# Second layer of a two-layer trunk: 82 of 128 weight half units multiplied as high and low parts, ScalarE making half the convolution's products

### Which function is being tuned?

```python
h = rms_norm(x, norm_g[1]) * (1 + scale) + shift
def conv_mixer(h, w_in, dw, dw_b, ln_g, ln_b, w_out):      # the second layer, D = 2048
    a, g, z = jnp.split(h @ w_in, 3, axis=-1)
    u = a * jax.nn.sigmoid(g)
    u = depthwise_conv(u, dw, taps=31) + dw_b              # along the tokens, per channel
    y = jax.nn.silu(layer_norm(u, ln_g, ln_b)) * jax.nn.silu(z)
    return y @ w_out
x = x + gate * out                                          # then a final rms_norm
```

### Which lines change?

82 half units of the second layer on the latent cores, 40 on the context core, are split as in the first layer. On both kinds these are units 70 to 75 and 120 to 131, both halves of each, and units 114 and 115; on the latent cores also both halves of units 110 to 113 and the first half of units 76 to 109. The activations get high and low parts too (`h_hi`, `h_lo`, `y2_hi`, `y2_lo`). In each four channel tiles, tiles 1 and 3 get their products from ScalarE, one activation per tap into a buffer of its own, `products_s`; VectorE still sums them. Some buffers move, the last bias is read later, and gate rows are made five units later.

```diff
+H_GROUPS = (2, 3, 0, 1)
+SCALAR_TILES = (1, 3)
...
-LATE += [(52, "gate1", 0), (53, "gate1", 1), (54, "gate1", 2), (55, "gate1", 3)]
+LATE += [(57, "gate1", 0), (58, "gate1", 1), (59, "gate1", 2), (60, "gate1", 3)]
+def split_halves(kd):
+    both = list(range(U_GLU)) + list(range(U_GLU + 2, U_GLU + 8)) + list(range(U_P + 4, W_UNITS))
+    both += list(range(U_P - (2 if kd.ctx else 6), U_P))
+    one = [] if kd.ctx else list(range(U_GLU + 8, U_P - 6))
+    return sorted([2 * u + part for u in both for part in range(2)] + [2 * u for u in one])
...
-        def direct(n):
-            return n >= 2 * U_GLU
+        def direct(kd, n):
+            return n not in CUT[kd]
...
# ScalarE
+            for i, g in enumerate(H_GROUPS):
+                feed(U_GLU + 3 + i)
+                act.wait_ge(h1_full, g + 1)
+                act.activation(h_hi[:, 4 * g:4 * g + 4], h1[:, 4 * g:4 * g + 4], ACT.Copy).then_inc(h1h_ready, 1)
+            feed(U_GLU + 12)
...
+            def tap_products(f):
+                n = f // 4 * len(SCALAR_TILES) + SCALAR_TILES.index(f % 4)
+                if n:
+                    act.wait_ge(products_used, n)
+                rows = products_s[:, 0:kd.out * TAPS].rearrange("p (b a) -> p b a", a=TAPS)
+                for a in range(TAPS):
+                    c, t = PC_TAPS + f * TAPS + a, kd.before - TAPS // 2 + a
+                    last = act.activation(rows[:, :, a], uT[:, f, t:t + kd.out], ACT.Copy, scale=par[:, c:c + 1])
+                last.then_inc(products_ready, 1)
             for j in range(4):
+                u = U_GLU + 8 * (j + 1)
                 tanh_of(C_GLU + 2 * j + 1, 4 + j)
                 store_u(j)
+                feed(u + 6)
+                tap_products(4 * j + SCALAR_TILES[0])
+                feed(u + 8)
+                tap_products(4 * j + SCALAR_TILES[1])
+                feed(min(u + 12, U_P - 6))
             for j in range(3):
+                if j == 2:
+                    feed(U_P - 2)
                 tanh_of(C_CZ + j, 8 + j)
+            feed(U_P)
...
+            for g in range(1, 4):
+                act.wait_ge(y2_ready, g + 1)
+                act.activation(y2_hi[:, 4 * g:4 * g + 4, 0:kd.out], y2T[:, 4 * g:4 * g + 4, 0:kd.out], ACT.Copy)\
+                    .then_inc(y2h_ready, 1)
+                feed(U_P + 4 * g + 4)
...
# VectorE
-            feed(U_CZ)
+            for i, g in enumerate(H_GROUPS):
+                feed(U_GLU + 3 + i)
+                dve.wait_ge(h1h_ready, i + 1)
+                dve.tensor_tensor(h_lo[:, 4 * g:4 * g + 4], h1[:, 4 * g:4 * g + 4],
+                                  h_hi[:, 4 * g:4 * g + 4].bitcast(F32), ALU.subtract).then_inc(h1_ready, 1)
+            feed(U_GLU + 12)
...
+                by_scalar = f % 4 in SCALAR_TILES
+                if by_scalar:
+                    n = f // 4 * len(SCALAR_TILES) + SCALAR_TILES.index(f % 4)
+                    dve.wait_ge(products_ready, n + 1)
+                    dve.tensor_reduce(convT[:, f, 0:out], rows, mybir.AxisListType.X, ALU.add).then_inc(products_used, 1)
+                else:
+                    dve.drain()
+                    dve.tensor_tensor(rows, moved, taps.unsqueeze(1).broadcast_to([P, out, TAPS]), ALU.mult)
+                    dve.drain()
+                    dve.tensor_reduce(convT[:, f, 0:out], rows, mybir.AxisListType.X, ALU.add)
...
-            u_after, z_after = ((0, 3, 6, 9), (11, 13, 14)) if kd.ctx else ((0, 4, 8, 12), (14, 15, 16))
-            for f in range(KT + 1):
-                if f in u_after:
-                    glu(u_after.index(f))
-                if f in z_after:
-                    i = z_after.index(f)
-                    silu_gate(C_CZ + i, 8 + i, z_gate[:, i * N:(i + 1) * N])
-                if f < KT:
-                    conv_tile(f)
+            for f in range(KT):
+                if f in (0, 3, 7, 11):
+                    glu((f + 1) // 4)
+                conv_tile(f)
+                u = U_GLU + 8 * (f // 4 + 1)
+                feed(min(u + (6, 8, 12, 12)[f % 4], U_P - 6))
+            for i in range(3):
+                if i == 2:
+                    feed(U_P - 2)
+                silu_gate(C_CZ + i, 8 + i, z_gate[:, i * N:(i + 1) * N])
+            feed(U_P)
```

More of the change, by code:

```diff
@@ L112 @@
 LATE += [(47, "var", 0), (48, "zt", 0), (48, "zt", 1), (49, "zt", 2), (50, "zt", 3)]
-LATE += [(52, "gate1", 0), (53, "gate1", 1), (54, "gate1", 2), (55, "gate1", 3)]
+LATE += [(57, "gate1", 0), (58, "gate1", 1), (59, "gate1", 2), (60, "gate1", 3)]
[4 more added lines that the diff above has]
+    return sorted([2 * u + part for u in both for part in range(2)] + [2 * u for u in one])
+CUT = {kd: split_halves(kd) for kd in (C_KIND, L_KIND)}
 def side_uses(kd):
@@ L166, in hybrid_trunk @@
         convT = sb("conv_t", [P, KT, P])
+        area = ExitStack()
+        products_s = sb("products_s", [P, P * TAPS], F32, area)
+        area.close()
         qT = sb("q_t", [P, HEADS, P])
@@ L172, in hybrid_trunk @@
         bias = sb("bias", [P, B_HEADS, KEYS])
-        xs = sb("x_seq", [P, 2, D])
-        x, gate = xs[:, 0], xs[:, 1]
+        x = sb("x_rows", [P, D])
+        area = ExitStack()
+        h_lo = sb("h_lo", [P, KT, P], F32R, area)
+        area.close()
+        gate = sb("gate", [P, D])
+        xs = (x, gate)
         area = ExitStack()
         h1 = sb("h1", [P, KT, P], F32, area)
+        area.close()
+        area = ExitStack()
+        fing = sb("final_g", [P, D], F32, area)
         area.close()
@@ L188, in hybrid_trunk @@
         area = ExitStack()
-        fing = sb("final_g", [P, D], F32, area)
+        h_hi = sb("h_hi", [P, KT, P], F32R, area)
         area.close()
@@ L198, in hybrid_trunk @@
         uT = sb("u_t", [P, KT, C_KIND.columns], F32, area)
+        area.close()
+        area = ExitStack()
+        y2_hi = sb("y2_hi", [P, KT, P], F32R, area)
+        y2_lo = sb("y2_lo", [P, KT, P], F32R, area)
         area.close()
@@ L258, in hybrid_trunk, with split_before, hi_slot, hi_freed @@
         x_done = sem("x_updated"); h1_full = sem("h1_full")
-        u_done = sem("u_done"); ut_ready = sem("u_t_ready"); conv_done = sem("conv_done"); zeroed = sem("zeroed")
+        u_done = sem("u_done"); ut_ready = sem("u_t_ready"); products_ready = sem("products_ready"); products_used = sem("products_used"); conv_done = sem("conv_done"); zeroed = sem("zeroed")
         centred = sem("centred"); var_in = sem("squares_of_conv"); squares_in = sem("squares_summed"); ln_full = sem("ln_full"); lt_ready = sem("ln_tanh_ready")
         y2_ready = sem("y2_ready")
+        h1h_ready = sem("h1_hi_ready"); h1_ready = sem("h1_lo_ready"); y2h_ready = sem("y2_hi_ready"); y2l_ready = sem("y2_lo_ready")
         weighted = sem("weighted"); fin_rstd = sem("final_rstd_ready")
         fin_act = sem("final_done_by_scalar"); fin_dve = sem("final_done_by_vector"); y_sent = sem("y_sent")
-        def direct(n):
-            return n >= 2 * U_GLU
[L269 to L273, removed]
+        def direct(kd, n):
+            return n not in CUT[kd]
+        def split_before(kd, n):
+            return sum(i < n for i in CUT[kd])
+        def hi_slot(kd, n):
+            return split_before(kd, n) % SPLIT
         def half_used(n):
             return n + 1
[L279 to L285, removed]
+        def hi_freed(kd, n):
+            cut = split_before(kd, n)
+            return CUT[kd][cut - SPLIT] if cut >= SPLIT else None
+        def wait_lo(e, kd, n):
+            e.wait_ge(lo_ready, split_before(kd, n + 1))
         def half_of(buffer, i, n):
@@ L357, in sync_program @@
             if not kd.ctx:
-                sp.dma_start(xs[:, 1], x_seq[P:]).then_inc(xs_in[1], 16)
+                sp.dma_start(gate[:], x_seq[P:]).then_inc(xs_in[1], 16)
             feed(4)
@@ L374, in sync_program @@
             sp.dma_start(gate_bias[0:P:REP], bias_rows[1]).then_inc(gb_in, 16)
-            feed(U_GLU + 4)
-            sp.wait_ge(w_used, half_used(2 * U_GLU - 1))
+            feed(U_P + 7)
+            sp.wait_ge(w_used, half_used(2 * U_P - 1))
             sp.dma_start(fing[:], final_g.broadcast_to([P, D])).then_inc(fg_in, 16)
@@ L435, in tokens_of @@
                     return seq_hi[:, t, kt], seq_lo[:, t, kt]
-                return y_hi[:, kt], y_lo[:, kt]
+                if c < C_GLU:
+                    return y_hi[:, kt], y_lo[:, kt]
+                if c < C_P:
+                    return h_hi[:, kt], h_lo[:, kt]
+                return y2_hi[:, kt, 0:kd.out], y2_lo[:, kt, 0:kd.out]
             def pair(u):
@@ L442, in pair @@
                     n = 2 * u + part
-                    wait_lo(pe, n)
+                    wait_lo(pe, kd, n)
                     pe.wait_ge(h_ready, n + 1)
@@ L446, in pair @@
                         cols = slice(c * N, (c + 1) * N)
-                        wh, wl = w_hi[:, hi_slot(n), cols], half_of(w_lo, W_LOADS[u], n)[:, cols]
```

(47 more changed lines are left out.)

### Where does the old version spend its time?

How to read it: one execution, slowest core, us unless ns; L and a number is a source line. 1 busy time by engine, 2 the same in 40 slices (tenths; PEclk the granted TensorE clock), 3 DMA queues, 4 the chain that set the end, 5 groups by cost and what they waited for, 6 DMA issues and landing times.

```text
span 692.7 us, 7405 instructions; the slowest of 8 cores (618.8 to 693.2 us)
## 1 busy us (share of the span) xinstructions
PE 634.6 (92%) x2758; PEld 372.4 (54%) x2758; DVE 392.2 (57%) x543; ACT 227.0 (33%) x350; POOL 2.7 (0%) x6
## 2 busy tenths in 40 slices
PE   0788888899999999889999997999999999989994
PEld 0455545588875667556666664544444444434331
DVE  1134324597777776775766665304988988362103
ACT  2231212454427755556656643100000010160002
POOL 0000000000000000000000000000000000000001
PEclk9999989999999999999999999999999999999998
DMA  7999999999999999999999999999988888969911
GB/s 227 422 413 422 419 411 419 422 420 419 377 421 419 388 422 423 420 397 317 338 334 339 345 415 404 418 421 420 308 294 306 284 285 308 305 244 423 409 53 41
DMA packets 34620, 247.20 MB, mean 357 GB/s; under 512 B 4016, under 2 KB 4016, under 8 KB 4880
## 3 DMA queue, kind: packets, MB, share of 16 engines
q1 hardware_dynamic: 34576, 246.64, 91.2%
HBM read 245.92 MB, written 0.70 MB: 356 GB/s over the span
## 4 chain that ended last, share of the span: by engine, by line
PE 81%; DMA 10%; DVE 3%; ACT 1%; issue 1%; SPq 1%; DVEq 1%; ACTq 0%
PE acc L489 32%; PE acc L494 9%; PE acc L496 9%; PE vec_acc L425 9%; PE acc L495 8%; DMA w_raw<-in_mods 8%; PE acc L451 2%; DMA w_raw<-in_weights 2%; PE side L601 2%; DVE w_lo L966 2%; PE side L621 2%; PE acc L452 1%; PE acc L453 1%; PE side L528 1%; PE side L515 1%
## 5 line engine op out<-in xcount | busy, mean ns | idle before, releaser
L966 DVE TENSOR_TENSOR w_lo<-w_raw,w_hi 128x1024 fp32r<-128x1024 f32 x136 | 160.6, 1222 | 57.4 <-ACT w_hi L727 53.4
L489 PE MATMUL acc<-w_raw,h 128*128 128x512 f32 x384 | 166.0, 593 | 0.0
L727 ACT ACTIVATE w_hi<-w_raw 128x1024 fp32r<-128x1024 f32 x136 | 136.7, 1050 | 60.2 <-DMA w_raw<-in_weights 50.2
L489 PEld LDWEIGHTS acc<-w_raw,h 128*128 128x128 f32 x384 | 72.5, 190 | 88.4 <-issue 88.0
L425 PE MATMUL vec_acc<-w_raw,cond_cols 128*32 128x512 f32 x672 | 87.0, 618 | 29.6 <-DMA w_raw<-in_mods 29.1
L494 PE MATMUL acc<-w_hi,seq_hi 128*128 128x512 f32 x224 | 92.7, 414 | 3.3 <-DVE w_lo L966 3.3
L496 PE MATMUL acc<-w_hi,seq_lo 128*128 128x512 f32 x224 | 88.7, 396 | 0.0
L495 PE MATMUL acc<-w_lo,seq_hi 128*128 128x512 f32 x224 | 88.3, 394 | 0.0
L494 PEld LDWEIGHTS acc<-w_hi,seq_hi 128*128 128x128 f32 x224 | 42.4, 189 | 30.1 <-issue 11.4
L489 PE MATMUL acc<-w_raw,y_t 128*86 128x512 f32 x128 | 56.1, 593 | 1.4 <-issue 1.4
L1221 DVE TENSOR_TENSOR products<-u_t,params 128x2666 f32<-128x2666 f32 x16 | 47.0, 2937 | 15.9 <-ACTq L898 14.3
(11 more groups left out here) (143 smaller groups left out, 521.2 us busy)
## 6 DMA issues: line engine op xcount, KB each, us to landing
w_raw<-in_weights SPq DMA_DIRECT2D x132, 1024.0 KB, 9.1
w_raw<-in_ada_w SPq DMA_DIRECT2D x64, 1024.0 KB, 9.2
w_raw<-in_mods SPq DMA_DIRECT2D x32, 1024.0 KB, 13.0
x_seq<-in_x_seq SPq DMA_DIRECT2D x2, 1024.0 KB, 6.1
bias<-in_biases SPq DMA_DIRECT2D x1, 1536.0 KB, 12.4
final_g<-in_final_g SPq DMA_DIRECT2D x1, 1024.0 KB, 13.8
cache_k_rows<-in_cache_k SPq DMA_DIRECT2D x1, 640.0 KB, 11.5
v<-in_cache_v SPq DMA_DIRECT2D x1, 640.0 KB, 12.8
```

The lines of the kernel that those rows point to most:

```text
L489: end = pe.matmul(out, rows, half_of(raw, W_LOADS[u], n)[:, cols], start=(kt == 0), stop=(kt == KT - 1))
L727: act.activation(w_hi[:, hi_slot(n)], half_of(raw, i, n), ACT.Copy).then_inc(hi_ready, 1)
L966: dve.tensor_tensor(half_of(w_lo, i, n), half_of(raw, i, n), w_hi[:, hi_slot(n)].bitcast(F32), ALU.subtract).then_inc(lo_ready, 1)
```

### How long did it take before?

| | context core 0 | latent core 6 |
|---|---|---|
| span, us | 693.2 | 692.7 |
| mean granted TensorE clock | 0.949 | 0.981 |
| TensorE busy in 440 to 600 us | 20.0 of every 20 until about 576 | 20.0 of every 20 |
| VectorE busy in 480 to 580 us, per 20 us | 19.3 to 19.5 | 17.2 to 19.5 |
| last sum of the convolution starts | 597.94 | 591.48 |
| mean over channels on TensorE starts (last quarter) | 599.01 | 603.28 |
| TensorE's wait for that sum (L672) | 24.1 | 0 |
| product of one tile (L1221), mean | 4.29 | 2.94 |

### What happened to the run time?

Change in run time: +0.72%.

The changed kernel takes 702.96 us (median of five runs, 700.07 to 705.42) against 697.5 us (five runs, 694.63 to 698.81) before: ratio 1.0072, 95% interval 1.0041 to 1.0104. It is slower by 0.7%. Times and ratios in this document are taken over executions in which no die ran at a clearly lower clock than the other. The profiled execution took 702.96 us.

The account below looks back on a forecast made before the run. VectorE was to limit the convolution: 29 us per four tiles, 30 to 31 with hand-overs. Latent cores: 693 + 6 - 8 = 691 us; taking 4 off the 697.5 median gave 693.5 us, range 683 to 712.

Parts of the forecast that it names:

- likeliest case: Whole kernel: 693.5 us, faster by over 0.5% with chance 0.47.
- slow side: ScalarE in the convolution: taps every 0.36 us, 37 us per four tiles, kernel about 715 us; slower by over 0.5%: 0.28.
- the period: Time per four channel tiles of the convolution: VectorE's 29 us plus waits between engines, some 30 to 31 us.
- hand-overs: Waits inside each four tiles, products for their one buffer and high parts behind products: a few us added.
- The convolution: Latent cores' middle stage: VectorE becomes the limit, and it ends near 597 us instead of 592.
- Behind the last sum: After the convolution: four split units, 11 us, then the channel mean near 609 us instead of 603.3.
- The start: Start of the second layer: twelve split halves save 4 us, so the first convolution starts at about 474 us.
- The last product: End of the latent cores: 24 split halves save 8.3 us, as transfers had slack there.
- The tap products: ScalarE's 62 products per four tiles in the convolution: 0.25 us a tap, 15.5 us in all.
- The context core: Sheds eight products of 4.29 us from VectorE, ends well below and stops mattering; it had lost 24.1 us waiting.

### Why was the prediction wrong?

The measured 702.96 us lay inside the range of 683 to 712, but the likeliest case was 693.5 and faster, and the kernel became slower by 0.7%. That the range held it was luck: its slow side was argued from tap products at 0.36 us each, which did not come.

- **Main cause.** The split halves among the convolution's tiles closed a ring through three engines. ScalarE works in program order and held the high parts of units 84 and 85 (and their like later on) behind the 31 tap products of the second tile; TensorE had to pass these units before it transposed the next `u`; and ScalarE's next products needed that `u`. One turn took 31.7 or 33.4 us for four tiles, where TensorE alone had taken 28.4, although no engine was busy for more than 29.5 of the 33.4. With only every second of these halves split, a turn still took 31 us and the kernel 701.0 us; with that same work and the halves prepared two units earlier it took 27.05 us and the kernel 686.7 us. With all the halves and the earlier preparation from the first store on, the kernel took 697.7 us, level with the kernel before; with units 76 to 113 direct, 686.1 us.
- **The step that failed: the period.** The prediction had VectorE as the limit at 29 us per four tiles and added "a few us" of hand-overs, 30 to 31 in all. The load was sized well: VectorE was busy for 28.6 us. The hand-overs were not a small addition to the fullest engine but a loop of their own, and two links of it were left out: TensorE's two units, 6.5 us or 8.1 with a lowered clock, and its transposes. Over three periods on core 6 the mean was 32.8 us ((573.64 - 475.15) / 3). At the full clock the ring's 31.7 is near the figure forecast, for another reason: VectorE was not what limited. Taking four of its eight low parts away, 4.6 us, together with four high parts on ScalarE, brought the later periods from 31.7 to 31.05 us where the clock was full in both. With the ring opened and all halves kept, the periods fell to 30.4 us with VectorE busy for 28.6 of them. (TensorE's forecast 25.8 us per four tiles should read 25.6, 28.4 less eight times 0.35; nothing hangs on it.)

The stages of core 6, each as its change against the kernel before:

| stage, us | forecast | measured |
|---|---|---|
| second layer's start to the first store | -4 | -4.2 |
| first store to the last sum | +9 | +13.1 |
| last sum to the channel mean | +0.7 | +3.5 |
| channel mean to the last product | 0 | -1.3 |
| last product | -8.3 | -6.4 |
| tail behind TensorE | 0 | +1.4 |
| second layer in all | about -2 | +6.1 |

- **The convolution** missed by 4.1 us, of which 3.4 are the lowered clock in two of its periods. In the profile of the kernel before the clock stays at 1.00 all through this stage, and TensorE never waits in it.
- **Behind the last sum** 3.5 us were added where 0.7 was allowed: ScalarE made the eight high parts of units 110 to 113 only when the convolution was done, and TensorE waited 2.4 us for the first low part. That is program order again, on the other side of the same stage.
- **The start** saved what was forecast. That the first store of core 6 stands only 2.1 us earlier in the profile comes from a second layer that started 2.2 us later; no run shows why, and it varies by ten us between profiles of kernels with the same first layer.
- **The last product** saved 6.4 us on core 6, where its first unit ran at the lower clock (5.33 us instead of 3.64), and 8.1 on cores 2 and 4. With units 76 to 113 direct, what is left of the change makes the kernel 1.75% faster, and the second layer 9 to 11 us shorter on the latent cores.
- **The tap products** were estimated at 0.25 us each and measure 0.257. The page "ScalarE: Activation LUTs" of the Trainium skill, section "What ACT_TABLE_LOAD costs", gives 186 ns + 0.833 ns an element, 93 ns more for a pointer operand and an overlap of 93 ns; as an estimate from that page 86 elements with one such operand repeat every 258 ns, and the trace agrees (257 ns). Its parts do not fit here: one record lasts 444 ns where those figures give 351, and neighbours overlap by 187 ns. The way to a slower kernel that the prediction named, taps at 0.36 us, did not happen. It named the right place, ScalarE between two stores, with the wrong reason.
- **The context core** did what was said: its wait of 24.1 us for the convolution is gone and it ends at 655.6 us, which the metric doesn't see.

### What carries over to other kernels?

Before work is moved onto an idle engine, follow one datum round: which of its instructions stand behind that work in its program, who waits for them, and whether that engine's next input depends on the waiter. If it does, the sum of the links is a lower bound of the period, beside the busy time of each engine; shares of busy time show none of it, the chain of waits shows it as a pattern that repeats. The cure is order, not less work: prepare what the next engine needs before the long block, by as much as the slots allow, but not ahead of an instruction that opens the next stage.

### What was not expected of the hardware?

A short wait of TensorE can cost more than its length. After its wait of 2.79 us for a low part the starts of its split matmuls of 512 columns are 0.43 us apart from 500.29 us on, and 0.23 again from 504.55 us. The granted clock of these windows, core 6 of the changed kernel (columns: window, length, busy time and count of TensorE, its weight loads, VectorE, ScalarE and GpSimd, granted clock, share and GB/s of DMA):

```profile
499.00:502.00 3.00, 2.50 (x7) 2.01 (x8) 3.00 (x4) 2.42 (x4) 0.00 (x0) 0.70 0.68 276
502.00:504.50 2.50, 2.50 (x5) 1.05 (x4) 2.18 (x3) 0.00 (x0) 0.00 (x0) 0.68 0.00 0
504.50:508.00 3.50, 3.50 (x16) 2.29 (x16) 3.32 (x3) 0.00 (x0) 0.00 (x0) 1.00 0.70 234
```

The stretch with starts 0.43 us apart is the 1.2 GHz level, the one with 0.23 the 2.4 GHz one. The same two units take 8.1 us with the fall in them and 6.5 us where the clock stays at 1.00, so the fall costs 1.7 us. The length of the wait does not tell whether it comes: after a wait of 2.05 us at 532.85 us the clock fell, after one of 2.00 us at 566.26 us it did not, and in the kernel with every second unit split it stayed at 1.00 from 506.3 to 537.3 us through waits of 1.5 and 2.05 us. The page "TensorE: Matmul & The Clock Gate" of the Trainium skill, section "Wait — 56ns, not 53.3ns?", gives 426.7 ns from start to start at the lower clock and 215.7 at the upper for 512 columns; the first agrees with 0.43 here, while the split matmuls of this kernel repeat at 0.23.
